# Prompt attention of a hybrid decoder step: one block, units of two heads over 512 packed key columns

### What is the reference?

```python
def nsa_attention(q, kv_full, win_full, gates, cmp_w):
    ...
    ck = compress_blocks(kv[:, :, :2], cmp_w)          # 31 blocks of 32 keys, stride 16
    p_c = masked_softmax(jnp.einsum('bqhgd,bnhd->bqhgn', qg, ck[:, :, 0]), mask_c)
    o_cmp = jnp.einsum('bqhgn,bnhd->bqhgd', p_c, ck[:, :, 1])
    ...
    p = masked_softmax(...)                            # selected blocks of 64 keys, 8 of them
    o_slc = ...
    p_w = masked_softmax(s_w, m_w[None, :, :, None, None, :])   # window of 512 keys
    o_win = jnp.einsum('bnqhgk,bnkhd->bnqhgd', p_w, wb[:, :, :, 1])
    g = jax.nn.sigmoid(gates)
    o = g[..., 0:1] * o_cmp + g[..., 1:2] * o_slc + g[..., 2:3] * o_win
```

### Which lines change?

There are now 20 units, each of two heads (one of either key/value group) and 512 key columns per head: query tile 3 of one branch alone, tiles 2 and 0 of one branch side by side, or tile 1 of both branches side by side. The two heads of a unit use the two row halves of TensorE for the scores and its two column halves for the values, in alternating instructions. ScalarE copies one head's transposed probabilities and VectorE the other's. On VectorE the inversion of unit u-1 now stands behind the mask and maxima of unit u. The compressed branch's chain is spread over the first iterations of the same loop, its two scalings are moved to GpSimd, and its values are added with four heads' rows at a time behind a head's units. All is one block, so the queue issues the past's loads at its start; the lines for the queue are the same. There are three buffers of probabilities, two pairs of score banks and one pair of banks for the transposes.

The added lines, without the removed ones, which stand above:

```diff
     nc, io = net.nc, net.io
+    KINDS = (((3, 0, 0),), ((3, 1, 0),), ((2, 0, 0), (0, 0, 384)), ((2, 1, 0), (0, 1, 384)), ((1, 0, 0), (1, 1, 256)))
+    units = [(j, segs) for j in range(4) for segs in KINDS]
+    N = len(units)
+    T0, T1, OUT, BLOCKS = 4, 5, (6, 7), 7
+    SCORED_AHEAD, CMP_TURN = 3, 8
     with ExitStack() as st:
         sb = lambda n, s: st.enter_context(net.buf(n, s))
         pTc, cvd = sb("pT_cmp", [P, 2, 4, P]), sb("cvd", [P, 2, 4, DH])
+        sc = pTc.rearrange("p h t (j n) -> p h t j n", j=4)
+        s32 = pTc.rearrange("p h t (j n) -> p (h t j) n", j=4)
         g5 = gates.rearrange("p t (h j r) -> p t h j r", h=2, r=3)
...
+        ckT, mx32, sm = sb("ckT", [P, 32]), sb("mx", [P, 32]), sb("sm", [P, 2, 4, 4])
+        room = net.at("attention_room", [P, 2, 2, 512], F32, net.w_at)
+        probs2, pT1 = sb("probs", [P, 2, 2, 512]), sb("pT", [P, 2, 512])
+        probs, pT = (probs2[:, 0], probs2[:, 1], room[:, 0]), (pT1, room[:, 1])
+        nmx, sums, mx = sb("nmx", [P, 3, 2, 2]), sb("sums", [P, 3, 2, 2]), sb("mxp", [P, 3, 2, 2])
+        blocks, kept, c_scored, c_masked, centred, c_exped, c_gated, c_masked01, c_probs, c_turned, c_kept = (net.sem(n) for n in (
+            "blocks", "kept", "c_scored", "c_masked", "centred", "c_exped", "c_gated", "c_masked01", "c_probs", "c_turned", "c_kept"))
+        scored, maxed, exped, inverted, weighted, turned0, turned1, kept0, kept1, summed, finished, out_kept, order = (net.sem(n) for n in (
+            "scored", "maxed", "exped", "inverted", "weighted", "turned0", "turned1", "kept0", "kept1", "summed", "finished", "out_kept", "order"))
...
             @block.tensor
             def _(pe):
                 def scores(u):
+                    j, segs = units[u]
+                    if u >= 2:
+                        pe.wait_ge(exped, u - 1)
+                    for qt, br, at in segs:
+                        n = P * (qt + 1)
+                        for h in range(2):
+                            mm = pe.matmul(net.ps[:, 2 * (u % 2) + h, at:at + n], qT[64 * h:64 * h + 64, j, P * qt:P * qt + P],
+                                           kT[64 * h:64 * h + 64, br, 0:n], start=True, stop=True, skip_group_check=True)
+                    mm.then_inc(scored, 1)
 
                 def turn(u):
 
                     pe.wait_ge(weighted, u + 1)
+                    if u == 0:
+                        pe.wait_ge(c_masked, 2)
+                    else:
+                        pe.wait_ge(kept0, u)
+                        pe.wait_ge(kept1, u)
+                    if u == CMP_TURN - SCORED_AHEAD:
+                        pe.wait_ge(c_kept, 2)
+                    for h, sem in enumerate((turned0, turned1)):
+                        for k in range(4):
+                            mm = pe.transpose(net.ps[:, T0 + h, P * k:P * k + P], probs[u % 3][:, h, P * k:P * k + P], net.ident[:])
+                        mm.then_inc(sem, 1)
 
                 def weigh(u):
+                    j, segs = units[u]
+                    if u % 5 == 0 and j >= 2:
+                        pe.wait_ge(out_kept, j - 1)
+                    pe.wait_ge(kept0, u + 1)
+                    pe.wait_ge(kept1, u + 1)
+                    for qt, br, at in segs:
+                        for k in range(qt + 1):
+                            for h in range(2):
+                                v0 = (384 if br == 0 else 640) + 64 * h
+                                mm = pe.matmul(net.ps[64 * h:64 * h + 64, OUT[j % 2], P * qt:P * qt + P], kv[:, k, v0:v0 + 64],
+                                               pT[u % 2][:, h, at + P * k:at + P * k + P], start=(u % 5 == 0 and k == 0), stop=False,
+                                               skip_group_check=True)
                     mm.then_inc(summed, 1)
 
+                def add_compressed(j):
+                    if j == 0:
+                        pe.wait_ge(c_kept, 2)
+                    for h in range(2):
+                        mm = pe.matmul(net.ps[64 * h:64 * h + 64, OUT[j % 2], :], cvd[:, h, j, :], pTc[:, h].rearrange("p t n -> p (t n)"),
+                                       start=False, stop=True, skip_group_check=True)
+                    mm.then_inc(finished, 1)
+                for tt in range(4):
+                    for h in range(2):
+                        pe.matmul(net.ps[64 * h:64 * h + 64, BLOCKS, 0:32], kv[:, tt, 64 * h:64 * h + 64], wc[:, h, tt, :],
+                                  start=(tt == 0), stop=(tt == 3), skip_group_check=True)
+                for h in range(2):
+                    for tt in range(4):
+                        mm = pe.matmul(net.ps[:, BLOCKS, P + 64 * h:P + 64 * h + 64], wv4[:, h, tt].rearrange("p i n -> p (i n)"),
+                                       kv[:, tt, P + 64 * h:P + 64 * h + 64], start=(tt == 0), stop=(tt == 3), skip_group_check=True)
+                mm.then_inc(blocks, 1)
+                scores(0)
+                pe.wait_ge(kept, 1)
+                for qt in range(4):
+                    for j in range(4):
+                        for h in range(2):
+                            mm = pe.matmul(net.ps[:, T0 + h, P * qt + 32 * j:P * qt + 32 * j + 32],
+                                           qT[64 * h:64 * h + 64, j, P * qt:P * qt + P], ckT[64 * h:64 * h + 64, :], start=True, stop=True,
+                                           skip_group_check=True)
+                mm.then_inc(c_scored, 1)
+                for i in range(1, N + SCORED_AHEAD + 1):
                     if i < N:
                         scores(i)
+                    if i == CMP_TURN:
+                        pe.wait_ge(c_probs, 1)
+                        pe.wait_ge(kept0, i - SCORED_AHEAD)
+                        pe.wait_ge(kept1, i - SCORED_AHEAD)
+                        for h in range(2):
+                            for qt in range(4):
+                                mm = pe.transpose(net.ps[:, T0 + h, P * qt:P * qt + P], sc[:, h, qt].rearrange("p j n -> p (j n)"), net.ident[:])
+                        mm.then_inc(c_turned, 1)
+                    if 0 <= i - SCORED_AHEAD < N:
+                        turn(i - SCORED_AHEAD)
+                    if i > SCORED_AHEAD:
+                        weigh(i - SCORED_AHEAD - 1)
+                    if i in (10, 15, 20):
+                        add_compressed(i // 5 - 2)
+                add_compressed(3)
 
             @block.gpsimd
             def _(pool):
                 for u in range(N):
+                    j, segs = units[u]
                     pool.wait_ge(inverted, u + 1)
+                    for h in range(2):
+                        for s, (qt, br, at) in enumerate(segs):
+                            x = probs[u % 3][:, h, at:at + P * (qt + 1)]
+                            ins = pool.tensor_scalar(x, x, sums[:, u % 3, h, s:s + 1], g5[:, qt, h, j, 1 + br:2 + br], ALU.mult, ALU.mult)
+                    ins.then_inc(weighted, 1)
+                    if u == 4:
+                        keep = split_free(c["cmp_01"], t=4, n=32)[:, :, None, :].broadcast_to([P, 4, 4, 32])
+                        pool.wait_ge(c_gated, 1)
+                        for h in range(2):
+                            pool.tensor_tensor(sc[:, h], sc[:, h], keep, ALU.mult).then_inc(c_masked01, 1)
+                        pool.wait_ge(c_masked01, 2)
+                        pool.tensor_tensor(s32, s32, sm.rearrange("p h t j -> p (h t j)")[:, :, None].broadcast_to([P, 32, 32]), ALU.mult).then_inc(c_probs, 1)
 
             @block.scalar
             def _(act):
+                for i in range(N + SCORED_AHEAD):
+                    if i == CMP_TURN:
+                        act.wait_ge(c_turned, 1)
+                        act.activation(pTc[:, 0], split_free(net.bank(T0), t=4, n=P), ACT.Copy).then_inc(c_kept, 1)
+                    if i >= SCORED_AHEAD:
+                        u = i - SCORED_AHEAD
+                        act.wait_ge(turned0, u + 1)
                         if u >= 2:
                             act.wait_ge(summed, u - 1)
+                        act.activation(pT[u % 2][:, 0], net.bank(T0), ACT.Copy).then_inc(kept0, 1)
                     if i < N:
                         act.wait_ge(maxed, i + 1)
+                        if i >= 3:
+                            act.wait_ge(turned0, i - 2)
+                            act.wait_ge(turned1, i - 2)
+                        for s, (qt, br, at) in enumerate(units[i][1]):
+                            n = P * (qt + 1)
+                            for h in range(2):
+                                ins = act.activation(probs[i % 3][:, h, at:at + n], net.ps[:, 2 * (i % 2) + h, at:at + n], ACT.Exp,
+                                                     bias=nmx[:, i % 3, h, s:s + 1], accum_out=sums[:, i % 3, h, s:s + 1])
+                        ins.then_inc(exped, 1)
+                    if i == 4:
+                        act.wait_ge(centred, 1)
```

(137 more changed lines are left out.)

### What did one profiled run look like?

The page is one execution under the profiler, slowest core; times in us unless marked ns, Lnnn a source line. Parts: engine busy times, 40 slices in busy tenths (PEclk is TensorE's granted clock), DMA queues, the critical chain, the costliest instruction groups (busy, mean ns, idle before and its releaser), DMA issues. The chain is left out here.

```text
span 1925.0 us, 31769 instructions
## 1 busy us (share of the span) xinstructions
PE 1817.0 (94%) x13126; PEld 1681.7 (87%) x13126; DVE 998.6 (52%) x1705; ACT 702.3 (36%) x1436; POOL 365.9 (19%) x522
## 2 busy tenths in 40 slices
PE   8997998988999999999999999899898999999997
PEld 8996656578999999999889998776797999999997
DVE  6572553236766666222764624534545766665224
ACT  4641443133533333222534532333324433333123
POOL 0110321004222222011010003243021322221110
PEclk9996999589999999999899999877798999999998
DMA  5210650012222222232222221301231222222221
GB/s 201 67 35 12 204 171 23 1 55 77 66 77 88 77 89 76 78 89 81 74 66 88 77 81 45 154 1 66 66 102 46 89 88 78 88 77 83 80 83 66
DMA packets 53203, 152.43 MB, mean 79 GB/s; under 512 B 7219, under 2 KB 18931, under 8 KB 52419
## 3 DMA queue, kind: packets, MB, share of 16 engines
q1 hardware_dynamic: 53058, 150.40, 24.5%
HBM read 138.12 MB, written 16.39 MB: 80 GB/s over the span
## 5 line engine op out<-in xcount | busy, mean ns | idle before, releaser
L769 PE MATMUL ps<-x_high,w_high 128*128 128x288 f32 x2288 | 690.4, 302 | 25.4 <-DVE x_low L1437 14.6
L770 PE MATMUL ps<-x_low,w_high 128*128 128x288 f32 x2288 | 681.3, 298 | 0.0
L771 PE MATMUL ps<-x_high,w_low 128*128 128x288 f32 x2288 | 678.9, 297 | 0.0
L769 PEld LDWEIGHTS ps<-x_high,w_high 128*128 128x128 f32 x2288 | 434.8, 190 | 34.8 <-DVE x_low L1437 21.5
L771 PEld LDWEIGHTS ps<-x_high,w_low 128*128 128x128 f32 x2288 | 437.0, 191 | 0.0
L770 PEld LDWEIGHTS ps<-x_low,w_high 128*128 128x128 f32 x2288 | 436.0, 191 | 0.3
L746 DVE TENSOR_TENSOR w_low<-w_raw_ahead,w_high 128x1024 fp32r<-128x1024 f32 (+1 forms) x128 | 154.1, 1205 | 222.1 <-ACT w_high L741 222.0
L741 ACT ACTIVATE w_high<-w_raw_ahead 128x1024 fp32r<-128x1024 f32 (+1 forms) x128 | 130.7, 1023 | 248.1 <-PE ps L771 219.5
L769 PE MATMUL ps<-g_high,w_high 128*128 128x288 f32 x704 | 209.0, 297 | 1.7 <-ACT ub L878 1.7
L770 PE MATMUL ps<-g_low,w_high 128*128 128x288 f32 x704 | 210.0, 298 | 0.0
L771 PE MATMUL ps<-g_high,w_low 128*128 128x288 f32 x704 | 209.2, 297 | 0.0
(11 more groups left out here) (419 smaller groups left out, 2586.4 us busy)
## 6 DMA issues: line engine op xcount, KB each, us to landing
w_raw_ahead<-in_w_up SPq DMA_DIRECT2D x44, 512.0 KB, 3.6
w_raw<-in_w_up SPq DMA_DIRECT2D x44, 512.0 KB, 3.6
w_raw_ahead<-in_w_odd SPq DMA_DIRECT2D x36, 512.0 KB, 3.3
w_raw<-in_w_even SPq DMA_DIRECT2D x19, 512.0 KB, 3.5
w_raw_ahead<-in_w_down SPq DMA_DIRECT2D x16, 512.0 KB, 3.5
w_raw<-in_w_down SPq DMA_DIRECT2D x16, 512.0 KB, 3.5
ptok<-in_cache_tok SPq DMA_DIRECT2D x32, 192.0 KB, 2.5
w_raw_ahead<-in_w_mix SPq DMA_DIRECT2D x16, 384.0 KB, 3.2
```

The lines of the kernel that those rows point to most:

```text
L769: pe.matmul(out, self.high[:, s, at, :], high(k)[:, cols], start=(k == 0), stop=False)
L770: pe.matmul(out, self.high[:, s, at, :], low(k)[:, cols], start=False, stop=False)
L771: return pe.matmul(out, self.low[:, s, at, :], high(k)[:, cols], start=False, stop=(k == kt - 1))
```

### How fast was the old version?

| what | value |
|---|---|
| median of 3 runs | 1914.34 us (1911.87 to 1921.72) |
| profiled execution, own time | 1926.81 us |
| its span | 1925.0 us |
| TensorE busy in the span | 1817.0 us (94%) |
| granted TensorE clock, mean | 0.938 |
| TensorE clock from 163 to 186 us | 0.50 |
| TensorE clock from 186 to 200 us | 0.51 |
| TensorE clock from 200 to 260 us | 1.00 |
| from 220 to 240 us: TensorE, VectorE, ScalarE, GpSimd busy | 20.00, 11.46, 10.39, 6.70 us |
| DMA from 200 to 260 us | 204 to 257 GB/s, none left from 280 us |

### Faster or slower?

The edit saved 3.7% of the run time.

The changed kernel takes 1846.20 us (median of 4 runs, 1843.42 to 1849.13) against 1913.21 us before: 67.0 us less, ratio 0.9632 with a 95% interval from 0.9599 to 0.9665. The forecast was 1856 us, between 1836 and 1880.

What follows compares the result with a forecast made beforehand. VectorE and ScalarE taking turns was taken to bound the loop. Units 62, compressed chain 6, head 14, half-clock units 8, filling and draining 8 made 98 us against 161; the 63 us gain was weighed to 58: 1856 us, between 1836 and 1880.

Steps and rivals of the forecast that it cites:

- No engine is at its limit in the loop; VectorE and ScalarE take turns: Old attention loop: VectorE's inversion waits for the exponential, holding up the next mask and maximum; 3.69 us per pair of units.
- The new order lets the busiest engine set the pace: Attention loop: putting the next unit's maxima ahead of the inversion makes VectorE and ScalarE overlap, so the busiest sets the pace.
- VectorE 3.1 us per unit; TensorE near 3 if the halves overlap, about 5 if not: New loop: estimated cost of 1,024 columns on each engine; mostly overlap was expected.
- The 62 us for 20 units: New loop: all its units at VectorE's estimated 3.1 us each, gaps included.
- The sum of 98 us for the stage: Whole attention stage after the change, against 161 us before: 63 us less with full overlap.
- weighed down to a gain of 58 us: Whole kernel: expected saving, set between 63 us with full overlap and 36 without any.
- 6 us for the compressed chain: New loop: VectorE's added time for the compressed branch's chain, 6 us on top of the units.
- 14 for the head: Start of the stage: 14 us kept for compressed blocks and scores at the half clock.
- 8 for first units at the half clock: Start of the new loop: 8 us added because the first units run at TensorE's half clock.
- Without any overlap, about 125 us for the stage: Attention stage if TensorE's halves run one after the other: 20 units of 5 us, saving 36 us.
- The past's loads land before the stage ends: Loads beside the stage: started 28 us earlier and needing some 62 us, they finish in time; what follows moves up equally.
- The way to slower (half clock throughout, no overlap): Attention stage: 20 units of 10 us plus 20 make 220 us, kernel about 1973 us; chance of slower 0.03.

### Why was the prediction right, and where its reason was wrong?

**The main cause.** TensorE set the pace of the prompt's attention before and after the change, and the change lets its halves work at the same time. With both heads of a unit put on the same half in the new loop, the kernel took 1880.15 us against 1846.20: some 34 of the 67.0 us gained are the overlap in the loop. A unit of 1,024 columns takes 3.11 us with it and 4.83 without. The Trainium skill (TensorEngine Tiling (Array Packing), "Theoretical Speedup") gives up to two times for a dimension of at most 64; here scores went from 1.91 to about 1.06 us and values from 1.89 to 1.03, 1.8 times each. The 64 compressed scores ahead of the loop gained by it too: 6.88 us with the heads in turns against 13.03 before, at a granted clock of 0.50 both times.

**"No engine is at its limit in the loop; VectorE and ScalarE take turns": wrong.** This was the step that failed. The waits that were read were real (VectorE for the exponential, ScalarE for the maxima), but they hid behind TensorE, whose groups followed each other without a gap for the whole of the pair's 3.69 us; TensorE was busy for all of 20 us from 220 to 240 us. With the maxima put ahead of the inversion in the old kernel and nothing else changed, it took 1914.26 us against 1914.56 (ratio 0.9997, 0.9968 to 1.0026), the pair kept its 3.69 us, and VectorE waited 1.47 us for scores instead.

**"The new order lets the busiest engine set the pace": right only for the new loop.** With the inversion put back ahead of the next unit's mask and maxima in the new loop, the kernel took 1858.47 us, 12.3 more by the medians; put behind them in the old loop, it changed nothing that was measured. The new loop needs the order because TensorE's 3.11 us are less than the 3.5 to 4.5 us of a turn-taking unit.

**"VectorE 3.1 us per unit; TensorE near 3 if the halves overlap, about 5 if not": right in size.** TensorE needs 3.11 us with overlap and 4.83 without; VectorE needs 2.88 (3.11 less its 0.23 us of waiting). The 62 us for 20 units were worked out from VectorE, which does not set the pace; that TensorE's estimate met VectorE's at the same number is why the sum came out in spite of the wrong cause for the old pace. That was luck.

**The sum of 98 us for the stage: 6 us too much; weighed down to a gain of 58 us, it was 9 short.** The sum had 62 us for the units, 6 for the compressed chain, 14 for the head, 8 for first units at the half clock, and 8 for filling and draining; the stage took 91.6 us. TensorE's clock was 0.50 from 163 to 178 us and 0.92 from 178 to 186. The slow start cost some 12 us, not 14 and 8: the first mask came 6.1 us into the stage, and the five units from it to 185.15 us took 21.2 us, 5.6 more than at 3.11 each. One stall was not named, though the 6 us for the compressed chain cover its 4.7: where the compressed probabilities are scaled on GpSimd (4.4 us), transposed and copied inside the loop, the masks of the ninth and tenth unit are 7.81 us apart in place of 3.11, and TensorE waits 2.06 us for VectorE's copy of them.

**Without any overlap, about 125 us for the stage: near, by a wrong addition.** The prediction's own terms add up to 130 us (100 for the units, 14, 8 and 8), or 136 with the compressed chain. With both heads of a unit on one half the stage took 128.0 us (158.02 to 285.99). The sum for the slower case, in the same way, has 20 us beside the units where the main sum has 30.

**"The past's loads land before the stage ends": right, but not what mattered.** The block ends only when the queue has issued its whole list, stores included, which took from 157.9 to 236.1 us. With the list held back until the sixth unit's scores, and so begun at 186.9 us, the loop still ended at 251 us, but TensorE waited until 266.1, and the kernel took 1866.61 us, 20.4 more. Before the change that list ended far ahead of the loop and cost nothing.

**The rest of the gain.** With the compressed chain in a block of its own ahead of the loop the kernel took 1865.37 us, 19.2 more: 11.6 us later at the loop's last copy, the rest mostly a wait for the same list. That run also put the compressed scores back to head after head, so up to 6 of the 11.6 us belong to the overlap of the halves; the two were not separated. The loop's 34 and these 19 leave some 14 us. Packing to 512 columns is the likely source, which is not shown: without overlap the new loop needs 4.83 us for 1,024 columns where the old one needed 1.6 times 3.69, or 5.90; the old unit of 128 columns cost TensorE 0.36 + 0.42 + 0.26 = 1.04 us, the one of 512 the other 2.65. Packing alone was not run, and the parts need not add up.

**The way to slower (half clock throughout, no overlap)** did not come: from 220 to 240 us the clock was 1.00, and the halves overlapped.

### What carries over to other kernels?

When each group of an engine starts before the record of the one ahead of it has ended, for a whole period, that engine is the first to suspect of setting the pace, however long the waits of the others look; one experiment that takes such a wait away then shows it, as here (1914.26 us against 1914.56). Matmuls with 64 rows or 64 columns are worth issuing in turns on both halves of TensorE (here 1.09 us against 1.58 head after head), and then the order on the other engines has to be good enough to keep up. In one block the engine that only issues transfers counts as well: when the computing gets shorter, its list can become what the block waits for.

### What was not expected of the hardware?

The halves overlap in part even when they are not addressed in turns. The 16 value instructions of a unit took 1.58 us with one head's 8 ahead of the other's 8; alternating they took 1.09 and on one half alone 1.96. In that run an instruction of the next group is even recorded ahead of the last ones of the group before it:

```profile
209.63 1.25 PE L343 MATMUL ps<-pT,kv 128*64 128x128 f32 x13
...
210.61 0.64 PE L353 MATMUL ps<-pT_cmp,cvd 128*64 128x512 f32 x1
...
210.72 0.49 PE L343 MATMUL ps<-pT,kv 128*64 128x128 f32 x3
```

An idle wait costs more than its length. Where the queue began its list at 186.9 us and TensorE stood idle for 15.76 us, the sample attention's first 128 matmuls took 7.83 us in place of 4.52. With the compressed chain in a block of its own they took 7.83 us too, there behind 7.98 us of idling. The first window is that of these matmuls in the run with the late list, the second theirs in the changed kernel (length, busy us and instructions of PE, PEld, DVE, ACT and POOL, then the granted clock, DMA share and GB/s):

```profile
266.00:274.00 8.00, 7.92 (x130) 7.89 (x131) 0.00 (x0) 0.00 (x0) 0.00 (x0) 0.50 0.93 303
```

```profile
249.40:254.10 4.70, 4.61 (x131) 4.60 (x132) 0.00 (x0) 0.00 (x0) 0.00 (x0) 1.00 0.63 227
```

The granted clock was 0.50 (1.2 GHz) behind the wait, against 1.00 (2.4 GHz) in the changed kernel. These matmuls start 16.6 us later than in the changed kernel (266.08 against 249.49) and take 3.3 us longer, which makes up 19.9 of the 20.4 us lost.
